# Four layer-norm transitions worked in a context half and a latent half

**Profiler page.** The page is one execution under the profiler, slowest core; times in us unless marked ns, Lnnn a source line. Parts: engine busy times, 40 slices in busy tenths (PEclk is TensorE's granted clock), DMA queues, the critical chain, the costliest instruction groups (busy, mean ns, idle before and its releaser), DMA issues.

```text
span 2097.1 us, 32091 instructions
## 1 busy us (share of the span) xinstructions
PE 1988.6 (95%) x13467; PEld 1613.3 (77%) x13467; DVE 999.6 (48%) x1772; ACT 764.6 (36%) x1119; POOL 902.8 (43%) x423
## 2 busy tenths in 40 slices
PE   6999999989998788999999998999999999989997
PEld 2677887868864677667788786778888779979996
DVE  3575078263247643468705836782111336552123
ACT  2522222263334322562222224422222374455343
POOL 0444444435414220444444444444444444448884
PEclk9999999999999888999999999999999999999998
DMA  9664356222320343436624723662322132225551
GB/s 333 212 209 163 121 166 206 101 87 94 111 50 13 80 86 87 143 102 215 214 81 151 235 87 111 208 203 82 120 81 100 51 127 81 81 81 185 178 191 51
DMA packets 234115, 276.56 MB, mean 132 GB/s; under 512 B 48645, under 2 KB 203411, under 8 KB 233652
## 3 DMA queue, kind: packets, MB, share of 16 engines
q1 hardware_dynamic: 231226, 270.76, 40.5%
q10 hardware_dynamic: 2746, 3.76, 0.6%
HBM read 265.05 MB, written 9.44 MB: 131 GB/s over the span
## 4 chain that ended last, share of the span: by engine, by line
PE 81%; DVE 7%; ACT 4%; SPq 3%; issue 2%; DMA 1%; POOL 0%; POOLq 0%; DVEq 0%; ACTq 0%
PE psum L1297 81%; SPq L598 1%; ACT arena L932 1%; DVE rs L2180 1%; DMA arena<-in_ffn_wu 1%; DVE psum L2108 1%; DVE h L2159 1%; ACT w_hi L903 1%; DVE arena L2206 1%; DMA inverse_kept<-h 1%; SPq L705 0%; DVE h L2414 0%; SPq L780 0%; ACT u_hi L938 0%; SPq L691 0%
## 5 line engine op out<-in xcount | busy, mean ns | idle before, releaser
L2658 POOL TENSOR_TENSOR w_lo<-arena,w_hi 128x1024 fp32r<-128x1024 f32 x332 | 799.9, 2414 | 983.0 <-ACT w_hi L903 982.6
L1297 PE MATMUL psum<-u_hi,w_hi 128*128 128x512 f32 (+1 forms) x1888 | 698.7, 370 | 33.8 <-ACT u_hi L932 12.2
L1297 PE MATMUL psum<-u_hi,w_lo 128*128 128x512 f32 (+1 forms) x1888 | 688.8, 365 | 0.0
L1297 PE MATMUL psum<-u_lo,w_hi 128*128 128x512 f32 (+1 forms) x1888 | 673.9, 362 | 0.0
L903 ACT ACTIVATE w_hi<-arena 128x1024 fp32r<-128x1024 f32 x332 | 349.3, 1058 | 632.3 <-PE psum L1297 625.9
L1297 PEld LDWEIGHTS psum<-u_hi,w_hi 128*128 128x128 f32 x1888 | 362.1, 192 | 115.6 <-issue 34.7
L1297 PEld LDWEIGHTS psum<-u_hi,w_lo 128*128 128x128 f32 x1888 | 362.4, 192 | 54.5
L1297 PEld LDWEIGHTS psum<-u_lo,w_hi 128*128 128x128 f32 x1888 | 359.0, 191 | 53.3 <-issue 0.5
L2108 DVE SCALAR_TENSOR_TENSOR psum<-arena,sgc,psum 128x384 f32<-128x384 f32 x560 | 300.8, 615 | 0.0
L1297 PE MATMUL psum<-hid_hi,w_hi 128*128 128x512 f32 (+1 forms) x704 | 257.5, 366 | 1.4 <-POOL w_lo L2658 1.2
L1297 PE MATMUL psum<-hid_lo,w_hi 128*128 128x512 f32 (+1 forms) x704 | 255.3, 363 | 0.0
(11 more groups left out here) (263 smaller groups left out, 1619.7 us busy)
## 6 DMA issues: line engine op xcount, KB each, us to landing
arena<-in_ada_w SPq DMA_DIRECT2D x160, 384.0 KB, 3.5
arena<-in_ffn_wg SPq DMA_DIRECT2D x44, 1024.0 KB, 5.5
arena<-in_ffn_wu SPq DMA_DIRECT2D x44, 1024.0 KB, 8.4
arena<-in_ffn_wd SPq DMA_DIRECT2D x20, 2048.0 KB, 8.1
arena<-in_ada_w SPq DMA_DIRECT2D x8, 1536.0 KB, 17.0
arena<-in_ev_w_in SPq DMA_DIRECT2D x6, 2048.0 KB, 7.7
arena<-in_od_w_in SPq DMA_DIRECT2D x6, 2048.0 KB, 8.0
arena<-in_ffn_wd SPq DMA_DIRECT2D x4, 1024.0 KB, 4.9
```

Source lines behind the costliest of these rows:

```text
L1297: return pe.matmul(dst, w, x, start=first_, stop=last, skip_group_check=True)
L2658: pool.tensor_tensor(piece_shape(split_lo(pc), src), src, piece_shape(split_hi(pc).bitcast(F32), src), ALU.subtract).then_inc(S("lo_done"), 1)
```

**Starting point.**

| | before |
|---|---|
| median of 3 runs | 2093.95 us (2091.42 to 2098.43) |
| profiled execution | 2098.85 us, span 2097.1 us |
| TensorE busy | 1988.6 us (95%) |
| VectorE, ScalarE, GpSimd busy | 999.6, 764.6, 902.8 us (48, 36, 43%) |
| granted TensorE clock, mean | 0.974 of full speed |
| chain that ended last | TensorE 81%, VectorE 7%, ScalarE 4%, sync engine's queue 3% |

**Reference program.**

```python
def layer_norm(h, g, b):
    mu = jnp.mean(hf, -1, keepdims=True)
    var = jnp.mean(jnp.square(hf - mu), -1, keepdims=True)
    return ((hf - mu) * lax.rsqrt(var + LN_EPS)) * g + b

def modulate(h, shift, scale):
    return h * (1 + scale) + shift

def post_norm_residual(h, y, gate, weight, g, b):
    return layer_norm(DN_ALPHA * h + weight * gate * y, g, b)

def swiglu(h, wg, wu, wd):
    return (jax.nn.silu(h @ wg) * (h @ wu)) @ wd

h = post_norm_residual(h, swiglu(modulate(h, m[0], m[1]), ...), m[2], 0.5, ln_g, ln_b)
u = modulate(h, m[3], m[4])          # the next sub-layer's input, multiplied by its weights at once
```

**Modification.** At the transitions behind g = 0 to 3 the 512 columns are split in two halves, context (0) and latent (1), each with its own mean, squares, root and modulation. TensorE finishes the last part of the output tiles for the context half first (all four last row blocks of the SwiGLU's down product; tiles 4 to 7 behind the mixer), then for the latent half, with the context half's mean behind the latent half's second tile (the first of its split tiles behind the mixer) and the sum of its squares behind the last tile. The squares are now of centred values, two tiles by 256 columns in one instruction. The next sub-layer starts with four weight pieces at once (`first_quad`), context half and then latent half, and the latent half's two sums stand inside its context half. Two more homes hold weight pieces ahead of the ring, so six can be split early. The affine step on `h` moves behind the first tiles of the SwiGLU, and the loads from the third chunk of a SwiGLU on wait for its first product. The transition behind g = 4 and the last norm stay as they were.

```diff
+def piece_homes():
+    at = plan()[1]
+    ahead = {at[phase, g] + i: i for phase, g in (("even_in", 1), ("up_a", 2), ("up_a", 3), ("odd_in", 4))
+             for i in range(2)}
+    homes, holders, ring = [], [], []
+    for q in range(at["down_b", SUBS - 1] + FT - FA):
+        if q in ahead:
+            homes.append(("ahead", ahead[q]))
+            holders.append(None)
+        else:
+            homes.append(("ring", len(ring) % PIECES))
+            holders.append(ring[-PIECES] if len(ring) >= PIECES else None)
+            ring.append(q)
+    return homes, holders
...
+        pair_hi = [rounded("pair_hi0", 29696, PIECE), rounded("pair_hi1", 36864, PIECE)]
+        pair_lo = [rounded("pair_lo0", 35840, PIECE), rounded("pair_lo1", 37888, PIECE)]
...
+        HALVED = 4
+        AHEAD = 6
...
         @block.scalar
...
+            def squares(g, s):
+                for j in range(4):
+                    act.wait_ge(S("centred"), KT * g + 4 * s + j + 1)
+                    if s or j >= 2:
+                        act.wait_ge(S("sq_summed"), (KT - 2) * g + (2 + min(j, 1) if s and j < 2 else 3 * s + j - 1))
+                    act.activation(tmp[:, (j % 2) * NT:(j % 2 + 1) * NT].rearrange("p (k t) -> p k t", k=2),
+                                   centred_at(s, j), ACT.Square).then_inc(S("sq"), 1)
+            def half_rstd(g, s):
+                at = RSTD_BASE[g] + 2 * s
+                act.wait_ge(S("mean_sq"), MEAN_BASE[g] + s + 1)
+                act.activation(sq_bank(g), sq_bank(g), ACT.Ln, bias=eps[:, 0:1]).then_inc(S("rstd"), 1)
+                act.wait_ge(S("rstd"), at + 1)
+                act.activation(sq_bank(g), sq_bank(g), ACT.Exp, scale=-0.5).then_inc(S("rstd"), 1)
+            def half_u(g, s, j):
+                n = g + 1
+                act.wait_ge(S("normed"), KT * g + 4 * s + j + 1)
+                if s or j >= 2:
+                    act.wait_ge(S("u_lo"), U_BASE[n] + 4 * s + j - 1)
+                both = u_bank(g, j).rearrange("p (k t) -> p k t", k=2)
+                for i in range(2):
+                    k = 2 * j + i
+                    ins = act.activation(both[:, i], hs[:, k, s], ACT.Identity,
+                                         scale=modv[:, 24 * (n % 3) + 8 + k, s:s + 1],
+                                         bias=modv[:, 24 * (n % 3) + k, s:s + 1])
+                ins.then_inc(S("u_full"), 1)
+                act.wait_ge(S("u_full"), KT * n + 4 * s + j + 1)
+                act.activation(uhs[:, 2 * j:2 * j + 2, s], both, ACT.Copy).then_inc(S("u_hi"), 1)
+            def transition(g):
+                n = g + 1
+                act.preload_act_table_set("natural_log_exp_and_others")
+                first_pieces(n, 0, 2)
+                squares(g, 0)
+                half_rstd(g, 0)
+                act.wait_ge(S("mods"), n + 1)
+                half_u(g, 0, 0)
+                half_u(g, 0, 1)
+                first_pieces(n, 2, 3)
+                half_u(g, 0, 2)
+                first_pieces(n, 3, 4)
+                half_u(g, 0, 3)
+                squares(g, 1)
+                half_rstd(g, 1)
+                for j in range(4):
+                    half_u(g, 1, j)
+                first_pieces(n, 4, AHEAD)
...
         @block.tensor
...
+            def half_mean(g, s):
+                pe.wait_ge(S("resid"), resid_at(g, s, KT - 1))
+                pe.wait_ge(S("resid"), resid_at(g, 1, 0))
+                if s:
+                    pe.wait_ge(S("centred"), KT * g + 4)
+                pe.wait_ge(S("summed"), SUMMED_BASE[g] + (12 if s else 6 if g in FFN else 9))
+                at = half_cols(s)
+                mm(mean_bank(g, s), mean_w[:, :], stat_sum[:, at], True, False)
+                mm(mean_bank(g, s), mean_w[:, :], hv[:, tile_at(g, KT - 1)[0], at], False, True).then_inc(S("mean"), 1)
+            def half_sq(g, s):
+                pe.wait_ge(S("resid"), resid_at(g, 1, 1 if g in FFN else 4))
+                if s:
+                    pe.wait_ge(S("normed"), KT * g + 4)
+                pe.wait_ge(S("sq_summed"), (KT - 2) * g + 3 * (s + 1))
+                mm(sq_bank(g), mean_w[:, :], rs[:, 0:SEG], True, False)
+                mm(sq_bank(g), mean_w[:, :], rs[:, SEG:NT], False, True).then_inc(S("mean_sq"), 1)
+            def first_quad(g, phase, done):
+                pieces = [piece0[phase, g] + a for a in range(4)]
+                w = [[half(pc).rearrange("p (k f) -> p k f", k=KT) for half in (split_hi, split_lo)] for pc in pieces]
+                for s in range(2):
+                    cols = half_cols(s)
+                    for step in range(KT + 4):
+                        if step < KT:
+                            pe.wait_ge(S("u_hi"), U_BASE[g] + 4 * s + step // 2 + 1)
+                            for a in range(2):
+                                if s == 0 and step == 0:
+                                    pe.wait_ge(S("lo_done"), pieces[a] + 1)
+                                    pe.wait_ge(S("resid"), resid_at(g - 1, 1, 5))
+                                mm(bank[a][:, cols], w[a][0][:, step], uhv[:, step, cols], step == 0, False)
+                                mm(bank[a][:, cols], w[a][1][:, step], uhv[:, step, cols], False, False)
+                        k = step - 2
+                        if 0 <= k < KT:
+                            pe.wait_ge(S("u_lo"), U_BASE[g] + 4 * s + k // 2 + 1)
+                            for a in range(2):
+                                ins = mm(bank[a][:, cols], w[a][0][:, k], ulv[:, k, cols], False, k == KT - 1)
+                                if s and k == KT - 1:
+                                    ins.then_inc(S(done[a]), 1)
+                        if s == 0 and step == 2:
+                            half_mean(g - 1, 1)
+                        k = step - 3
+                        if 0 <= k < KT:
+                            for a in range(2, 4):
+                                if s == 0 and k == 0:
+                                    pe.wait_ge(S("hi_done"), pieces[a] + 1)
+                                    pe.wait_ge(S("resid"), resid_at(g - 1, 1, KT - 1))
+                                mm(bank[a][:, cols], w[a][0][:, k], uhv[:, k, cols], k == 0, False)
+                        k = step - 4
+                        if 0 <= k < KT:
+                            for a in range(2, 4):
+                                mm(bank[a][:, cols], w[a][0][:, k], ulv[:, k, cols], False, False)
+                    if s == 0:
+                        half_sq(g - 1, 1)
+                    for a in range(2, 4):
+                        pe.wait_ge(S("lo_done"), pieces[a] + 1)
+                        for k in range(KT):
+                            ins = mm(bank[a][:, cols], w[a][1][:, k], uhv[:, k, cols], False, k == KT - 1)
+                        if s:
+                            ins.then_inc(S(done[a]), 1)
...
+                        if t == 0 and 0 < g <= HALVED:
+                            first_quad(g, up, ("gate_mm", "gu_ready") * 2)
+                        elif t == 0:
                             first_pair(g, up, [bank[a][:, 0:TN] for a in range(2)], slice(T0, NT), ("gate_mm", "gu_ready"))
...
-                    steps = [(p, kt) for p in range(KT) for kt in range(t1 - last, t1)]
-                    if t0:
-                        steps.sort(key=lambda s: (s[0] > 1, s[1] == t1 - 1 if s[0] < 2 else 0))
-                    seen = t1 - last
-                    for p, kt in steps:
-                        t = tile_at(g, p)[1] if t0 else p
-                        pc = piece0[down, g] + kt - t0
-                        if kt >= seen:
-                            pe.wait_ge(S("lo_done"), pc + 1)
-                            pe.wait_ge(S("hid"), FT * f + kt + 1)
-                            seen = kt + 1
-                        ins = mm3(bank[t][:, 0:TN], split_hi(pc)[:, t * P:(t + 1) * P], split_lo(pc)[:, t * P:(t + 1) * P],
-                                  hidh[:, kt - t0, 0:TN], hidl[:, kt - t0, 0:TN], False, kt == t1 - 1)
-                        if kt == t1 - 1:
-                            ins.then_inc(S("y_done" if t0 else "y_half"), 1)
-                            if t0 and p == 2:
-                                first_mean(g)
+                    halved = t0 and g < HALVED
+                    for half in range(2) if halved else (None,):
+                        cols = slice(0, TN) if half is None else half_cols(half)
+                        steps = [(p, kt) for p in range(KT) for kt in range(t1 - last, t1)]
+                        if t0 and not half:
+                            early = 4 if halved else 2
+                            steps.sort(key=lambda s: (s[0] >= early, s[1] == t1 - 1 if s[0] < early else 0))
+                        if not half:
+                            seen = t1 - last
+                        for p, kt in steps:
+                            t = tile_at(g, p)[1] if t0 else p
+                            pc = piece0[down, g] + kt - t0
```

(190 more changed lines are left out.)

155 lines of the change are left out of this document (100 added, 55 removed).

**Predicted.** A chain across engines bounds the four transitions: idle gaps, width, extra sums and half clock lose 15 to 16 us each against about 13.3 before, 2 more each, about +9 in all: 2103 us, range 2082 to 2120.

**Effect.** Change in run time: +0.55%.

The changed kernel takes 2106.4 us (median of 7 runs, 2103.58 to 2111.01) against 2093.95 us (median of 7 too, 2090.04 to 2098.43). The ratio is 1.0055, with a 95% interval of 1.0042 to 1.0068: 0.6% slower.

The account below looks back on a forecast made before the run.

Parts of the forecast that it names:

- the wait behind the last tile gets shorter: At the four transitions: context residuals, mean and squares hide behind latent matmuls, shortening TensorE's wait; before, a transition lost about 13.3 us.
- this comes back ahead of the latent half: Latent statistics wait in ScalarE's order, so the latent half starts some 22 us after the context half's last sum.
- The price of the halves: In last tiles and first quad, 192 matmuls split into 256-column halves, 0.241 against 0.227 us: about 2.7 us a transition.
- The size of the holes: At each transition of the changed kernel, TensorE idles 8 to 9 us in three gaps, nearly what it lost before.
- Half clock: At each transition, "some half clock", unsized, adds to idle time, width and extra sums for a loss of 15 to 16 us.
- The way to the other side: Clock stays high through shorter gaps, weight pieces fill them: 4 us saved a transition, 2078 us; faster by over 0.3%: 0.31.

**Why the prediction was right.**

Predicted were 2103 us, about 9 us more than the kernel before; measured were 2106.4 us, 12.45 us more. The main cause: the two halves have to be paid for by matmuls of 256 columns, and what the split hides on one side it exposes on the other. The kernel before with that width alone, and no other part of the change, took 2107.64 us against 2094.8, as slow as the whole change (2106.4 against 2093.95). At the four transitions the width costs 8.8 us of the change's 11.9.

- **That the wait behind the last tile gets shorter** was right. From the last tile's last matmul to the next sub-layer's first the time went from 9.32 to 4.64 us behind g = 2, and by nearly as much at the other three, about 18 us in all.
- **That this comes back ahead of the latent half**, whose squares stand in ScalarE's order behind the context half's modulation, was right, and term by term. The prediction had the latent half start some 22 us after the context half's last sum, from pieces of 2 us (root and normalising), 9 (modulated pairs and weight pieces), 6.5 (squares and additions in turn) and 5 (sum, root, first pair). Behind g = 2 they measured 1.7, 8.2, 6.8 and 5.0, from 1297.33 to 1319.09, 21.8 us. Without the latent half's squares, sums and root the changed kernel took 2085.52 us, and its transitions were 18.1 us shorter, by estimate at most 6 of them from a clock that fell for less time. So about 18 us were hidden and about 18 newly exposed, and the width is the largest part of what is left.
- **The price of the halves** was put at 2.7 us a transition from the spacing of 0.241 us for two halves against 0.227 for the whole. Measured alone it was 1.7 to 2.9, 2.2 on the mean, a little less than the sum said; behind the first hole, the idle time ahead of the next sub-layer's first matmul, both widths run at the half clock, at which a pair of halves takes no longer (2 x 0.213 against 0.427 us).
- **The size of the holes** was too big: 8 to 9 us of idle time in three gaps. Behind g = 2 the marked waits are 3.49 + 0.16 + 1.86 + 0.26 = 5.8 us. Half clock stood in the sum as "some": with the extra sums it had the 4 us or so that idle time and width left of 15 to 16. Another 6.0 us there passed in matmuls further apart than at full rate, most of them at the lower clock (0.50 from 1300 to 1306, 0.72 from 1318 to 1324). That idle time was put too long and this too short, so that the sum came out near, was luck.
- **What the sum left out** is about as long as the step from +9 predicted to +12.4 measured. Behind the mixer of g = 1 GpSimd had two weight remainders (4.77 us) ahead of its additions, and TensorE stood 1.88 us for them. With the additions ahead of the remainders this wait went, and the first product came 2.1 us sooner. And behind g = 1 and g = 2 TensorE waited 0.74 and 0.76 us for rows of the modulation weights' product. The changed kernel waits there as well without the latent root (0.97 and 0.76 us) and with the additions first (0.90 and 0.78); the kernel before doesn't, with or without the narrow width. In the waits of VectorE in the changed kernel from 1300 to 1360 (total, times, longest) the weights themselves are late, while the kernel before shows no such wait there. The change puts these loads behind the sub-layer's first product: the first four go out at 1272.67 in the kernel before, ahead of the transition, and at 1329.62 in the changed one, behind it.

```profile
1344.48 0.36 PE L1425 MATMUL psum<-rs,one_hot 128*32 128x192 f32 x2 [0.76 <-ACT arena L960]
```

```profile
DVE psum L2320 <- DMA arena<-in_ada_w: 1.6, 2, 1.1
```

```profile
1272.67 3.64 SPq L610 DMA_DIRECT2D arena<-in_ada_w  x4
```

```profile
1329.62 1.90 SPq L675 DMA_DIRECT2D arena<-in_ada_w  x4
```

No run put the loads back alone, so the price of that wait is read from its length.
- **The way to the other side**, a clock that stays high with 4 us saved a transition, did not come: the clock fell behind the first hole as before, and at three of the four transitions behind the second too. Below the old time the kernel came only when the latent half's root was left out.

What stays open is how the 3.1 us between the width's 8.8 and the change's 11.9 divide: 1.9 to 2.1 for the additions and 1.5 for the late weights fill it, but single executions differ by 1.5 us at a transition, by whether the clock falls behind the second hole.

**What to carry to other kernels.**

When a dependent chain is cut in two so that the first part hides behind matmuls, follow the second part through the order of work on every engine: if it stands behind the first part's work there, the hole is only moved. Price the narrower matmuls on their own: here 6% on the stretch that is split is most of the result. Running the old kernel with the new shapes alone, and the new kernel with the suspected chain left out, separates the two in two runs.

**What the runs showed of the hardware.**

- Matmuls of 256 columns stand 0.1206 us apart (57.87 us for 480), those of 512 columns 0.227: the half costs 53% of the whole. At the lower clock they stand 0.213 us apart (nine steps from 1301.38 to 1303.30 in the changed kernel) and 0.427 us (1303.10 to 1303.53 in the kernel before), so there two halves cost what the whole does.
- The clock fell to its lower level not only behind waits of 3.5 us, but also behind one of 1.86 us (g = 2: 0.72 from 1318 to 1324), ahead of which TensorE had been busy for 6.00 and 5.06 of 6 us. Behind waits of 1.47 to 1.48 us it fell in one execution of the changed kernel at g = 0 and g = 1 (0.73 and 0.72 over the next 6 us) and not at g = 3 (1.00); in the execution with GpSimd's additions moved ahead it stayed at 1.00 at g = 0 and g = 1.
- The recurrence, in whose chain of waits DMA transfers stand, took between 254.6 and 266.9 us in five profiles, with no change to its code: a spread of 12.3 us, as large as the effect under study.
